# Seven small edits to a hybrid attention and expert kernel: who splits four weight tiles, one table load, two reorderings on TensorE, and the pacing of gathers and of one read-back

### What is the reference?

```python
def block(h):                                  # h: (528, 1024) float32
    z = rmsnorm(h) @ w_in                      # 22 + 16 tiles of 128 columns
    o_hg, o_at = hgrn2(...), sliding_window_attention(...)
    m = g_hg * (o_hg @ w_branch_hg) + g_at * (o_at @ w_branch_attn)
    h = h + m @ w_out                          # 1024 x 1024
    return h + peer(rmsnorm(h))

def peer(x):                                   # per token
    q = (x @ w_q).reshape(T, 8, 2, 128)        # 8 heads, 2 halves
    s = einsum('thcd,hcnd->thcn', q, subkeys)  # 128 keys a half
    sv, si = top_k(s, 16)
    top_s, idx = top_k(sums of the two halves, 16)       # 16 of 16384 experts a head
    g = softmax(top_s)
    a = gelu(einsum('td,thkd->thk', x, u[idx]))
    return einsum('thk,thkd->td', g * a, v[idx])
out = rmsnorm(h)[:, 16:]
```

### Which lines change?

- The low parts of the last four `w_out` tiles are computed on GpSimd; before, VectorE computed them.
- A one-element square root on ScalarE ahead of the first mean square goes away.
- In the first chunk of the `w_out` product, TensorE waits for the last branch result before bank 0; before, it waited for the one before last at bank 0 and for the last at bank 2.
- The transposition of the last tile of `ynat` stands ahead of the second early query product; before, it stood in its middle.
- Gathers beyond the first four start once the first group of gates is loaded, and VectorE does four more items ahead of the alternating blocks and 2.75 in place of 2.8125 a block in them; one u split moves behind them, and the load of u block 57 moves behind a load of gates and one of v.
- `acc` is read back by one load of 1.5 MB in step 83 of the v blocks, in place of three of 512 KB in steps 116, 118 and 120.

```diff
--- before.py
+++ after.py
@@ -103,7 +103,7 @@
 G_FIRST = 12
 ITEMS = 2 * P
 SLOTS = 4
-ITEMS_FIRST = SLOTS
+ITEMS_FIRST = 2 * SLOTS
 DOTS = 32
 FIN_AT = NK - 6
 GATES_TURN = 24
@@ -144,7 +144,7 @@
 
 def items_before(m):
 
-    paired = ITEMS_FIRST + (45 * min(m, NPAIR) + 15) // 16
+    paired = ITEMS_FIRST + (11 * min(m, NPAIR) + 3) // 4
     return min(ITEMS, paired + max(m - NPAIR, 0))
 
 
@@ -313,7 +313,6 @@
 
         stores = [tokens_in_pieces(act0[:, i]) for i in range(16)] + [tokens_in_pieces(act2[:, i]) for i in range(9)]
         ACC_STORES = range(16, 25)
-        ACC_BACK = (NK - 12, NK - 10, NK - 8)
         stores += [tokens_in_pieces(act3[0][:])]
         stores += [act4[:, 0:UP, i * GT:(i + 1) * GT] for i in range((P + EXTRA) // GT)]
         HOLE_STORES = range(26, len(stores))
@@ -417,10 +416,10 @@
             next_u(LAG - 1)
             next_v(1)
             next_u(LAG)
-            next_u(LAG + 1)
             sp.wait_ge(g_store[1], 16 * NPIECE // 2)
             next_gates(1)
             next_v(2)
+            next_u(LAG + 1)
             next_v(3)
             next_u(LAG + 2)
             next_u(LAG + 3)
@@ -431,13 +430,11 @@
                     next_v(m + 4)
                 if (m + 2) % GRP == GRP - 1 and (m + 2) // GRP + 2 < NGRP:
                     next_gates((m + 2) // GRP + 2)
-                if m in ACC_BACK:
-                    tt = 1 + ACC_BACK.index(m)
-                    if tt == 1:
-
-                        sp.wait_ge(S["acc_out"], 16)
-                        sp.wait_ge(S["prod_ok"], LAG + ACC_STORES[-1] + 1)
-                    sp.dma_start(acc[:, tt, :], acc_dram[:, tt - 1, :]).then_inc(S["acc_back"], 16)
+                if m == LAG + ACC_STORES[-1] + 3:
+
+                    sp.wait_ge(S["acc_out"], 16)
+                    sp.wait_ge(S["prod_ok"], LAG + ACC_STORES[-1] + 1)
+                    sp.dma_start(acc[:, 1:TT, :], acc_dram).then_inc(S["acc_back"], 16)
                 if m == LAG + HOLE_STORES[-1] + 3:
 
                     sp.wait_ge(S["u_mm"], NK)
@@ -513,7 +510,9 @@
             with pool.Fori(T_BRANCH // 2 + 1, (T_OUT + HELD[0] - 1) // 2, 1) as it:
                 for k in range(2):
                     split_lo(it * 2 + k, k, slot(k))
-            pool.wait_ge(S["w_lo"], T_KEYS)
+            split_lo(T_OUT + HELD[0] - 1, 0, slot(0))
+            for c in HELD:
+                split_lo(T_OUT + c, c % 2, {part: held[c][part][:] for part in held[c]})
             for k in range(2):
                 split_lo(T_KEYS + k, k, {p: keys[p][:, k * RH:(k + 1) * RH, :].rearrange("p r n -> p (r n)") for p in keys})
             with pool.Fori(T_WQ // 2, N_TILES // 2, 1) as it:
@@ -569,7 +568,7 @@
                     for q in range(SLOTS):
                         gather(q)
             assert ahead == EXTRA
-            pool.wait_ge(S["u_hi"], LAG + 2)
+            pool.wait_ge(gm_in[0], 16)
             for q in range(SLOTS, ITEMS):
                 gather(q)
 
@@ -761,7 +760,6 @@
 
                     act.wait_ge(S["m_ok"], DC)
                 split_hi(T_OUT + c, c % 2, held[c]["hi"][:] if c in HELD else None)
-            act.activation(rowstat[:, 1, 0:1], eps[:], ACT.Sqrt)
             split_keys(0)
             mean_square(0)
             split_keys(1)
@@ -1145,12 +1143,6 @@
                 dve.tensor_tensor(m["lo"][:, c, :], mtmp[:, s, 0, :], m["hi"][:, c, :].bitcast(F32),
                                   ALU.subtract).then_inc(S["m_ok"], 1)
 
-            dve.wait_ge(S["w_lo"], T_OUT + HELD[0] - 1)
-            for c in range(HELD[0] - 1, DC):
-                hi, lo = (held[c][p][:] for p in ("hi", "lo")) if c in HELD else (w[p][:, c % 2, :] for p in ("hi", "lo"))
-                dve.wait_ge(S["w_hi"], T_OUT + c + 1)
-                dve.tensor_tensor(lo, raw[:, c % 2, :], hi.bitcast(F32), ALU.subtract).then_inc(S["w_lo"], 1)
-
             dve.wait_ge(S["acc_in"], 16)
             dve.wait_ge(S["ffn_in"], 16)
             def turned_lo(tt):
@@ -1379,10 +1371,14 @@
             u_split(LAG - 1)
             u_split(LAG)
             weight_lo(0)
-            u_split(LAG + 1)
+            item(4)
+            item(5)
             v_split(1)
             weight_lo(1)
             weigh(2)
+            item(6)
+            u_split(LAG + 1)
+            item(7)
 
             summed = [next(vb for vb in range(NK) if items_before(vb + 1) >= DOTS * (c + 1)) for c in range(P // DOTS)]
             for vb in range(NK):
@@ -1408,7 +1404,7 @@
                 if vb == FIN_AT:
                     scaled(0)
 
-            dve.wait_ge(S["acc_back"], 16 * (TT - 1))
+            dve.wait_ge(S["acc_back"], 16)
             for tt in range(1, TT):
                 for j in (2 * tt - 2, 2 * tt - 1):
                     own = acc[:, tt, j % 2 * 512:(j % 2 + 1) * 512]
@@ -1698,8 +1694,8 @@
                 pe.wait_ge(S["m_ok"], c + 1)
 
                 for n in (4, 5, 6, 7, 0, 1, 2, 3) if c == 0 else range(2 * TT):
-                    if c == 0 and n in (0, 2):
-                        pe.wait_ge(S["br_f"], DC - 1 + n // 2)
+                    if c == n == 0:
+                        pe.wait_ge(S["br_f"], DC)
                     ins = out_product(n, c, parts(w, c % 2, slice(n % 2 * 512, (n % 2 + 1) * 512)))
                 ins.then_inc(S["w_used"], 1)
 
@@ -1725,10 +1721,10 @@
                 if tt:
                     turn_ynat(tt - 1)
 
-            def early_queries(n, half, chunks=range(DC)):
+            def early_queries(n, half):
 
                 own = slice(half * 2 * P, (half + 1) * 2 * P)
-                for c in chunks:
+                for c in range(DC):
                     ins = three(ps[:, n, own], parts(w, n, slice(c * P, (c + 1) * P)), parts(hT, c, own),
                                 c == 0, c == DC - 1)
                 return ins
@@ -1736,10 +1732,9 @@
             pe.wait_ge(S["w_lo"], T_WQ + 1)
             pe.wait_ge(S["ht_ok"], TT)
             early_queries(0, 0)
+            turn_ynat(TT - 1)
             pe.wait_ge(S["w_lo"], T_WQ + 2)
-            early_queries(1, 0, range(0, DC // 2))
-            turn_ynat(TT - 1)
-            early_queries(1, 0, range(DC // 2, DC))
+            early_queries(1, 0)
             pe.wait_ge(S["ht_ok"], 2 * TT)
 
             def u_step(n, k, c):
```

### What did one profiled run look like?

The page is one execution under the profiler, slowest core; times in us unless marked ns, Lnnn a source line. Parts: engine busy times, 40 slices in busy tenths (PEclk is TensorE's granted clock), DMA queues, the critical chain, the costliest instruction groups (busy, mean ns, idle before and its releaser), DMA issues.

```text
span 1621.8 us, 25194 instructions
## 1 busy us (share of the span) xinstructions
PE 1602.9 (99%) x9292; PEld 1422.1 (88%) x9292; DVE 1272.3 (78%) x2387; ACT 683.5 (42%) x1000; POOL 714.6 (44%) x464
## 2 busy tenths in 40 slices
PE   8999999999999999999999999999999999999998
PEld 8887777788889999999999999999999999887886
DVE  5763655646889899999769888888888888887886
ACT  5323454534334456666533333333333333333334
POOL 4774344433336565554246544444444444322220
PEclk9999999999999999999999999999999999999999
DMA  4222111433223369897889999999999899888884
GB/s 145 91 91 78 54 66 61 147 117 130 79 79 117 116 202 299 272 320 244 286 327 383 344 356 337 338 347 348 344 338 346 338 339 339 295 302 301 307 311 169
DMA packets 146638, 385.37 MB, mean 238 GB/s; under 512 B 11265, under 2 KB 60545, under 8 KB 146433
## 3 DMA queue, kind: packets, MB, share of 16 engines
q1 hardware_dynamic: 54720, 203.54, 34.4%
q0 software_dynamic: 41472, 151.01, 26.3%
q10 hardware_dynamic: 50368, 29.89, 6.1%
HBM read 355.03 MB, written 28.84 MB: 237 GB/s over the span
## 4 chain that ended last, share of the span: by engine, by line
PE 85%; DVE 7%; DMA 2%; POOL 2%; issue 2%; ACT 1%; SPq 0%; DVEq 0%; POOLq 0%; ACTq 0%
PE ps L1427 70%; PE ps L1508 5%; PE ps L1820 3%; PE ps L1447 2%; DVE hot_g L1352 1%; DVE hot_g L1356 1%; DVE hot_i L1353 1%; DVE rows L1308 1%; DMA vraw<-in_v 1%; DMA gates_dram<-piece 1%; POOL wlo L483 1%; PE ps L1782 1%; PE ps L1642 0%; PE ps L1620 0%; DMA raw<-in_wstream 0%
## 5 line engine op out<-in xcount | busy, mean ns | idle before, releaser
L1427 PE MATMUL ps<-hThi,uwhi 128*128 128x352 f32 x1024 | 335.9, 328 | 2.9 <-DVE uwlo L1278 2.0
L1427 PE MATMUL ps<-hTlo,uwhi 128*128 128x352 f32 x1024 | 329.8, 322 | 0.0
L1427 PE MATMUL ps<-hThi,uwlo 128*128 128x352 f32 x1024 | 329.8, 322 | 0.0
L1427 PE MATMUL ps<-vwhi,awhi 128*128 128x512 f32 x768 | 299.4, 390 | 2.8 <-DVE awlo L1301 2.8
L1427 PE MATMUL ps<-vwlo,awhi 128*128 128x512 f32 x768 | 299.7, 390 | 0.0
L1427 PE MATMUL ps<-vwhi,awlo 128*128 128x512 f32 x768 | 299.3, 390 | 0.0
L831 ACT ACTIVATE vwhi<-vraw 128x1024 fp32r<-128x1024 f32 x128 | 135.7, 1060 | 331.6 <-PE ps L1427 295.5
L557 POOL DMA_INDIRECT rows<-in_v,gidx x128 | 150.2, 1174 | 269.9 <-DVE acc L1324 251.5
L483 POOL TENSOR_TENSOR wlo<-raw,whi 128x1024 fp32r<-128x1024 f32 x64 | 159.4, 2490 | 237.9 <-ACT whi L601 237.9
L557 POOL DMA_INDIRECT rows<-in_u,gidx x128 | 177.6, 1388 | 196.0 <-DVE rows L1317 150.2
L787 ACT ACTIVATE uwhi<-uraw 128x1024 fp32r<-128x1024 f32 x128 | 135.7, 1060 | 258.4 <-PE ps L1427 237.4
(11 more groups left out here) (316 smaller groups left out, 2829.9 us busy)
## 6 DMA issues: line engine op xcount, KB each, us to landing
uraw<-in_uT SPq DMA_DIRECT2D x128, 512.0 KB, 4.8
vraw<-in_v SPq DMA_DIRECT2D x128, 512.0 KB, 5.5
raw<-in_wstream SPq DMA_DIRECT2D x71, 512.0 KB, 3.5
gmat<-gates_dram SPq DMA_DIRECT2D x32, 768.0 KB, 7.5
gates_dram<-piece ACTq DMA_DIRECT2D x11, 2048.0 KB, 12.6
xt<-in_xT SPq DMA_DIRECT2D x8, 264.0 KB, 6.1
acc<-in_x ACTq DMA_DIRECT2D x1, 2048.0 KB, 13.0
rows<-in_u,gidx POOLq DMA_INDIRECT x128, 6.9
```

Source lines behind the costliest of these rows:

```text
L1427: ins = pe.matmul(dst, lhs[a], rhs[b], start=first and i == 0, stop=last and i == 2)
```

### How fast was the old version?

| what | value |
|---|---|
| time before, median of 3 runs | 1621.94 us (1620.29 to 1623.62) |
| profiled execution, its own time | 1623.62 us |
| profiled execution, span | 1621.8 us |
| granted TensorE clock, mean | 0.998 |
| TensorE matmul busy | 1602.9 us (99%) |
| VectorE busy | 1272.3 us (78%) |
| ScalarE busy | 683.5 us (42%) |
| GpSimd busy | 714.6 us (44%) |
| chain that ended last | PE 85%, DVE 7%, DMA 2%, POOL 2%, issue 2%, ACT 1% |

### What was predicted before the run?

TensorE was taken to bound the kernel (PE 85% of the chain). Four early waits summed to +5.0 us; block 57 added 0.5 to 1 us, the read-back about 2: 1629.5 us predicted, range 1625.0 to 1634.0.

### What happened to the run time?

The edit cost 0.91% of the run time.

| what | before | changed |
|---|---|---|
| time, median | 1622.1 us (1620.29 to 1623.62, 5 runs) | 1637.96 us (1631.93 to 1639.98, 5 runs) |
| ratio, changed to before | | 1.0091, 95% interval 1.007 to 1.0112 |
| profiled execution, its own time | 1623.62 us | 1639.02 us |
| profiled execution, span | 1621.8 us | 1637.0 us |
| granted TensorE clock, mean | 0.998 | 0.996 |

The change costs about 15 us, twice what was forecast, and lands beyond the range.

The account below looks back on a forecast made before the run.

Parts of the forecast that it names:

- the term for block 57: At the first v blocks, gathers start ten us earlier and u block 57 is split later, against a need at about 820 us: +0.5 to 1 us.
- The first stage: Four places before the expert stage where edits make TensorE wait: +5.0 us at the point that read 387.48 us before.
- The wait for the last branch result in front of bank 0: First chunk of the w_out product: six matmuls of 0.23 us each now come after the wait, +1.4 us.
- The four low parts on GpSimd: Held w_out tiles: low part of tile 7 ready at about 364.4 us, wanted at about 362.8: +1.6 us.
- The table load of 1.28 us inside the first mean square: ScalarE's load moves from an idle stretch into the first mean square, delaying the first ynat and each later tile: +1.3 us.
- the 0.4 us of slack: Before the change, the first ynat ends at 369.26 us, 0.4 us before TensorE turns it.
- The last transposition ahead of a whole query product: It waits for the last ynat with a whole query product of 2.9 us behind it, instead of half: +0.7 us.
- Nothing behind took up the shift: Claim that nothing behind the point reading 387.48 us before absorbs the +5.0 us shift.
- The read-back in one piece: In the blocks of v alone, the 1.5 MB read-back should cost about 2 us; the three pieces cost nothing.

### Why the loss was twice the forecast

The forecast was 1629.5 us, about 7.5 us slower, in a range that ended at 1634; measured were 1637.96 us, a ratio of 1.0091 (1.007 to 1.0112).

**The main cause.** About half of the loss is one wait of TensorE in front of u block 57, the first u block behind a v block, and the slow clock behind it. In the changed kernel's trace TensorE waited 5.3 us there, and its granted clock was then 0.50 for some 5 us, which cost 2.6 us more. Moving only VectorE's split of that block (the subtraction that gives its low part) out from behind five other instructions brought the changed kernel from +14.8 us to +7.1 us over the kernel before. Most of the rest is in the first stage: its four edits alone cost 6.0 us (1627.71 us against 1621.79). The last 1.7 us of the trace came among the v blocks that stand alone.

**The step that failed** is the term for block 57. The prediction saw that gathers start earlier, that this split comes later and that TensorE wants the block at about 820 us, and put 0.5 to 1 us on that. It worked out no time for the landing of the load or for what VectorE has to do between the landing and the split. In the changed kernel's trace this term was 5.3 us of wait and 2.6 us of slow clock.

Three changes meet there. Gathers begin once the first gates are in, so from 808.7 to 820.6 us GpSimd issues six of them at 512 KB each; the load of the block is issued at 813.70 us behind 768 KB of gates and 512 KB of v in its own queue, and lands after 10.3 us. And the split stands in VectorE's program behind the split of v block 1, whose high part ScalarE writes after that of block 57. TensorE was ready for block 57 at 825.71 us and its high part was there at 825.11; VectorE had stood idle for 7.08 us until 826.44, but its next instruction was the split of v block 1, and the split of block 57 began at 829.72. Of the 5.3 us of wait, about 4.6 are this delay of the split; the rest is the landing.

Neither part alone does this: with only the load moved back in the queue the kernel took 0.9999 of the time before (0.9989 to 1.0009), and the load landed after 6.5 us; with only the early gathers and the late split it took 1.001 (1.0 to 1.0019). With the load put back in the changed kernel the loss was 9.9 us (7.1 to 12.7), as much as the other edits cost when measured alone. With the split moved forward it was 7.1 us (4.5 to 9.9), although the load took 11.2 us. So most of the cost was not the landing in itself but what had been put between the load and its consumer.

**The clock was not in the sum at all.** TensorE's granted clock fell to 0.50, its level of 1.2 GHz, behind the wait of 5.3 us, and about 18 matmuls took 0.29 us each where they take 0.16 at full clock. It fell for a shorter time behind waits at the same block of 1.84 us (early gathers and late split alone, 0.62 from 822 to 826 us) and of 2.65 us (the load put back in the changed kernel, 0.57 from 826 to 830 us). Behind the wait of 1.33 us at 813.72 us it stayed at 1.00. The Trainium skill, "TensorE: Matmul & The Clock Gate", section "What's actually happening", says that the gate sets the clock by how busy the engine has lately been and knows a half rate; by that rule, the trace agrees, with 0.50.

**The first stage came close to its forecast, with misses in its terms.** The sum was +5.0 us; the edits alone measured +6.0 us. They were measured together, so this split of the sum rests on the trace.
- The wait for the last branch result in front of bank 0: forecast 1.4 us, measured 1.42 us in the trace of the changed kernel.
- The four low parts on GpSimd, at 2.4 us each instead of 1.23 on VectorE: forecast 1.6 us of wait for the last of them, measured 0.71 us for the seventh tile (`held6lo`) and 1.34 us for the eighth (`held7lo`). That the seventh would also be late was missed.
- The table load of 1.28 us inside the first mean square: it stands in the chain between the squares (end 371.05 us) and the root (372.34 us). The forecast was 1.3 us; 0.93 us showed at once as a wait for the first normalised rows. That is the load less the 0.4 us of slack which the prediction named and did not take off. The Trainium skill, "ScalarE: Activation LUTs", section "What ACT_TABLE_LOAD costs", gives 1283 ns for the load and 2.66 us for a whole switch of sets with its drain; an estimate from these two figures is that the first stage would have lost 1.4 us more. The trace shows the load at that size, but the root starts 1.29 us behind the end of the squares, so here the measurement decides for the load alone.
- The last transposition ahead of a whole query product: it waited 1.40 us for its rows, forecast as 0.7 us.

**Nothing behind took up the shift,** as forecast: 5.4 us late at the last store of the gates, 4.9 us late in u block 55.

**The read-back in one piece** was forecast at about 2 us and measured alone as +2.3 us (ratio 1.0014, 1.0004 to 1.0024). Its profiled execution does not show this at the end of the span: TensorE waited 1.16 us behind the read-back, on a v load that took 7.83 us, and other v loads of that trace took as long without one. So the forecast size came out, and the mechanism, later v loads, is not shown by that trace. In the changed kernel a v load behind the read-back took 8.46 us and TensorE waited 2.26 us, but its waits among the v blocks alone add up to hardly more than before; of the 1.7 us lost there, about 1.6 are the slow clock behind that wait (granted 0.81 and 0.77), an estimate from seven matmuls at 0.42 to 0.43 us instead of 0.23 and the slower ones beside them. No term of the prediction had this.

**Not shown.** The changed kernel with the gathers starting late again was not run, so their share in the long wait rests on the landing times (6.5 us without them, 10.3 and 11.2 us with them, behind the same loads). One of the five timed runs of the changed kernel took 1631.93 us while the others took 1636 to 1640. That fits a load which in some runs lands earlier, but no trace of such a run was taken.

### What carries over to other kernels?

Where TensorE is 99% busy, cost an edit by the slack of the consumer it touches: landing of the load, plus everything that stands between landing and use in the program order of each engine on the way, against the time of need. Put the split of a tile where its input is ready and not behind an instruction whose own input another engine writes only afterwards; moving one line took back about 7.7 of 14.8 us here. When several edits touch the same tile's load, its neighbours' traffic and its place in the order, single terms near zero do not add up, and a wait of a few microseconds on TensorE is to be priced with the slow clock that may follow it.

### What did the runs show that was not expected?

- The cost of a wait at half clock: 5.4 us of added wait brought 2.6 us more, half as much again.
- The wait alone does not tell whether the clock falls. The kernel before waited 0.7 and 1.8 us in the v blocks, and in its stretches from 1404 to 1412 and from 1472 to 1480 us the granted clock was 1.00; with the early gathers and the late split alone, a wait of 1.84 us was followed by 0.62. In the changed kernel the clock was 0.81 from 1462 to 1466 us and 0.77 from 1466 to 1470 us, around a wait of 2.26 us. What makes the difference is not shown.
- The orders of two engines can chain one tile to another: the late load of u block 57 also held up v block 1, which had been asked for 10.8 us earlier, because ScalarE takes the u block first and VectorE the v block first.
